# An output projection with seven block products in place of eight

## The chip, the cores and the metric

The kernel runs on one core of a Trainium2 chip. The metric is the device time of one execution in microseconds (us), as the median of several runs. Traces come from the hardware profiler, one execution each. Engines are named as in the profile: PE is TensorE's matmuls, PEld its weight loads, DVE is VectorE, ACT is ScalarE, POOL is GpSimd, SP is SyncE, which issues most transfers.

## The reference

One layer of a streaming encoder, for 1024 prompt frames and 32 sample frames, with D_MODEL = 1024. All inputs are float32.

```python
n = rmsnorm(h, g_mix[l])
z = n @ w_in[l]
...
a_out, s_re, s_im = ssm_branch(u_ssm, ...)      # ends in (y @ w_glu_a) * sigmoid(y @ w_glu_b)
p_out, p_hist = pool_branch(u_pool, ...)
merged = jax.nn.sigmoid(gate_ssm) * a_out + jax.nn.sigmoid(gate_pool) * p_out
h = h + merged @ w_out[l]
n2 = rmsnorm(h, g_ffn[l])
h = h + (jax.nn.silu(n2 @ w_ffn_gate[l]) * (n2 @ w_ffn_up[l])) @ w_ffn_down[l]
...
y = rmsnorm(h, g_final)
```

The change concerns `merged @ w_out[l]`: (1056 x 1024) by (1024 x 1024).

## The kernel before

Activations lie transposed: 8 tiles (KD) of 128 features, each with all T = 1056 frames along the free axis. Every float32 matrix product is made of three products of a rounded type (fp32r): each operand x is split in a high part (x rounded) and a low part (x minus the high part), and high x high, high x low and low x high are added up in PSUM. So each weight slab has a high part, which ScalarE makes (`split`), and a low part, which GpSimd makes (`lo`); each activation tile has a high part by ScalarE and a low part by VectorE.

PSUM has eight banks; `bank_a` and `bank_b` are three each, `aux` the last two. A tile of 1056 results takes three banks with 352 columns each.

Five programs, one per engine, run side by side and wait for each other by semaphores that count up. The order within an engine is the order in which its instructions are written. The helper `tt_` issues all two-operand VectorE instructions, so that they share one line (L1410).

The stages around the change, in order of time:

1. Gated products (tiles T_GLU = 32 to 47; `tile` calls in a loop of four turns on TensorE). For each n of 8, one tile in `bank_a` (y times w_glu_a) and one in `bank_b` (y times w_glu_b). ScalarE's `glu(n)` takes the sigmoid of the second, splits the next weight slab, and makes the high part of merged tile n; VectorE's `merge(n)` multiplies the first with the stored gate, then with the sigmoid, adds the pooled branch (`merged`), and makes the low part. SP loads the stored gate and pooled tile for each n.
2. Output projection (T_OUT = 48 to 55). Eight `tile` calls, one for each 128 output features: 8 blocks of the contraction x 3 terms x 3 banks of 352 columns. Weight slabs of 128 output columns go through `stage` (two slots). The residual x is loaded into `hT` once all gated products are done; VectorE adds the result to `hT` and makes the low part of the scaled tile for the feed-forward (`hg_lo`), ScalarE its high part (`hg_hi`) and its square, GpSimd adds up the squares (`sq_sum`).
3. First tiles of the feed-forward (T_FFN = 56 and on), which take `hg_hi` and `hg_lo`, with the norm's row sums in between (`sum_squares`, `spread_rows`).
4. The rest of the feed-forward already uses seven products in place of eight (Strassen's scheme in Winograd's form) for a pair of 128-wide output tiles: the contraction is halved into two halves of 4 blocks (KH), the frames into two halves of 528 (HALF), and seven products of 4 blocks each, out of sums and differences of quarters, give the four quarters of the result. `pair`, `product`, `pair_high` and `pair_low` do that; a product takes two banks (a couple) with 264 columns each.

## Time and profile before

| | us |
|---|---|
| median of 3 runs | 1277.59 (1275.43 to 1280.33) |
| the profiled execution's own time | 1279.06 |
| its span in the profile | 1277.3 |
| TensorE matmuls busy | 1243.6 |
| VectorE busy | 702.2 |
| ScalarE busy | 408.2 |
| GpSimd busy | 550.1 |
| gated products (stage 1), in the trace | 344.5 to 436.8 |
| output projection (stage 2), in the trace | 436.8 to 528.9 |

The profile is of one execution; its own time lies within the three runs, 1.5 us above their median. Busy times of different engines overlap, so they don't add up to the span. A row of the timeline gives start, duration, engine, line, operation, what it writes and reads, and in brackets the idle time of the engine ahead of it and what ended it. The duration of an instruction that was held up inside the engine includes that.

### The profile page before, as it was taken

The numbers are of one execution on the slowest core, as the hardware profiler recorded it, in microseconds if no ns is written. First come the engines' busy times: TensorE is split into PE (matmuls) and PEld (weight loads), VectorE is DVE, ScalarE is ACT, GpSimd is POOL, SyncE is SP. The second block draws the span as 40 slices with busy tenths as digits, with TensorE's granted clock in tenths as the row PEclk, the third lists the DMA queues.
The fourth block names the chain that finished last, engine by engine and source line by source line (L and its number), as shares of the span: only waits on it lengthen the run. The fifth ranks groups of instructions, "written<-read, shape, count | busy, mean of one in ns | idle before, by whom it ended". The sixth has DMA issues, their size and how long they took to land.

```text
span 1277.3 us, 20030 instructions
## 1 busy us (share of the span) xinstructions
PE 1243.6 (97%) x8606; PEld 1234.9 (97%) x8606; DVE 702.2 (55%) x847; ACT 408.2 (32%) x581; POOL 550.1 (43%) x335
## 2 busy tenths in 40 slices
PE   7999999999999999998899999999999999999997
PEld 7999999999999999998899999999999999999997
DVE  6795798828455633278944343434343434343545
ACT  5623311416122223224342424242424242424431
POOL 2312121201221244424974747474747474747731
PEclk9999999999999999998999999999999999999998
DMA  9369522154254531102112121212121212121103
GB/s 323 93 146 174 117 72 88 43 123 150 71 183 151 174 110 33 50 33 66 34 37 64 36 64 36 64 36 65 35 66 35 66 34 66 35 66 34 66 26 112
DMA packets 126289, 104.69 MB, mean 82 GB/s; under 512 B 9568, under 2 KB 112096, under 8 KB 126208
## 3 DMA queue, kind: packets, MB, share of 16 engines
q1 hardware_dynamic: 125056, 103.46, 27.9%
q8 instruction: 62, 1.02, 0.3%
q10 hardware_dynamic: 1152, 0.06, 0.1%
q14 instruction: 19, 0.16, 0.0%
HBM read 82.80 MB, written 17.43 MB: 78 GB/s over the span
## 4 chain that ended last, share of the span: by engine, by line
PE 86%; DVE 8%; issue 2%; ACT 1%; DMA 1%; POOL 1%; SPq 0%; DVEq 0%; ACTq 0%; POOLq 0%
PE psum L577 32%; PE psum L782 30%; PE psum L818 14%; PE psum L854 4%; DVE S L1410 1%; PE psum L769 1%; PE psum L597 1%; DVE sc_a L1410 1%; DVE low_a L1410 1%; DVE low_b L1410 1%; DMA xs<-in_x_turned 1%; DVE sc_b L1410 1%; PE psum L689 1%; POOL w_lo L1308 1%; PE psum L631 1%
## 5 line engine op out<-in xcount | busy, mean ns | idle before, releaser
L1308 POOL TENSOR_TENSOR w_lo<-stage,w_hi 128x1024 fp32r<-128x1024 f32 (+1 forms) x50 | 121.3, 2427 | 423.0 <-ACT w_hi L916 411.4
L782 PE MATMUL psum<-op_hi,w_hi 128*128 128x264 f32 x1120 | 228.3, 285 | 4.5 <-issue 1.7
L782 PE MATMUL psum<-op_hi,w_lo 128*128 128x264 f32 x1120 | 226.4, 283 | 0.0
L1410 DVE TENSOR_TENSOR hT<-psum,hT 128x1056 f32<-128x1056 f32 (+2 forms) x104 | 113.0, 1087 | 152.0 <-PE psum L818 80.8
L782 PEld LDWEIGHTS psum<-op_hi,w_hi 128*128 128x128 f32 x1120 | 173.4, 189 | 5.0 <-issue 3.5
L782 PEld LDWEIGHTS psum<-op_hi,w_lo 128*128 128x128 f32 x1120 | 173.9, 189 | 0.0
L577 PE MATMUL psum<-x_hi,w_hi 128*128 128x352 f32 x720 | 155.0, 324 | 1.1 <-DVE UP L1410 0.5
L577 PE MATMUL psum<-x_hi,w_lo 128*128 128x352 f32 x720 | 154.2, 323 | 0.0
L577 PE MATMUL psum<-x_lo,w_hi 128*128 128x352 f32 x720 | 154.2, 323 | 0.0
L782 PE MATMUL psum<-low_a,w_hi 128*128 128x264 f32 x720 | 146.3, 285 | 0.0
L577 PEld LDWEIGHTS psum<-x_hi,w_hi 128*128 128x128 f32 x720 | 121.5, 188 | 2.0 <-issue 1.0
L577 PEld LDWEIGHTS psum<-x_lo,w_hi 128*128 128x128 f32 x720 | 121.9, 188 | 0.0
L577 PEld LDWEIGHTS psum<-x_hi,w_lo 128*128 128x128 f32 x720 | 121.9, 188 | 0.0
L916 ACT ACTIVATE w_hi<-stage 128x1024 fp32r<-128x1024 f32 (+1 forms) x48 | 48.3, 1006 | 224.2 <-PE psum L577 206.6
L782 PEld LDWEIGHTS psum<-low_a,w_hi 128*128 128x128 f32 x720 | 111.8, 188 | 0.0
L1346 POOL TENSOR_TENSOR w_lo<-pair_y,w_hi 128x512 fp32r<-128x512 f32 x50 | 71.9, 1444 | 56.1 <-ACT w_hi L1147 55.3
L1346 POOL TENSOR_TENSOR w_lo<-stage,w_hi 128x512 fp32r<-128x512 f32 x50 | 68.0, 1363 | 57.8 <-ACT w_hi L1147 57.1
L818 PE MATMUL psum<-f_hi,w_hi 128*128 128x352 f32 x384 | 82.7, 324 | 0.0
L818 PE MATMUL psum<-f_hi,w_lo 128*128 128x352 f32 x384 | 82.3, 323 | 0.0
L818 PE MATMUL psum<-f_lo,w_hi 128*128 128x352 f32 x384 | 82.3, 323 | 0.0
L782 PE MATMUL psum<-low_b,w_hi 128*128 128x264 f32 x400 | 81.3, 285 | 0.0
L1410 DVE TENSOR_TENSOR part<-psum,part 128x528 f32<-128x528 f32 x20 | 14.0, 701 | 97.8 <-PE psum L782 97.8
(265 smaller groups left out, 2267.6 us busy)
## 6 DMA issues: line engine op xcount, KB each, us to landing
stage<-in_w_in SPq DMA_DIRECT2D x22, 512.0 KB, 4.6
stage<-in_w_ffn_up SPq DMA_DIRECT2D x14, 512.0 KB, 3.8
stage<-in_w_ffn_down SPq DMA_DIRECT2D x12, 512.0 KB, 4.1
pair_y<-in_w_ffn_gate SPq DMA_DIRECT2D x12, 512.0 KB, 5.0
stage<-in_w_ffn_gate SPq DMA_DIRECT2D x10, 512.0 KB, 3.7
pair_y<-in_w_ffn_down SPq DMA_DIRECT2D x10, 512.0 KB, 4.5
xs<-in_x_turned SPq DMA_DIRECT2D x8, 528.0 KB, 8.5
mp_scratch<-gate_t SPq DMA_DIRECT2D x8, 528.0 KB, 3.4
```

Of the source, the lines that this page charges most:

```text
L577: mm = pe.matmul(banks[:, b, 0:BLK], w[:, slot, col:col + P], x[:, k, b * BLK:(b + 1) * BLK], start=(i == 0 and step == 0), stop=(i == len ...
L597: mm = pe.matmul(banks[:, b, 0:BLK], w[:, n, k * P:(k + 1) * P], x[:, k, b * BLK:(b + 1) * BLK], start=first, stop=last)
L631: mm = pe.matmul(aux[0:2 * H, q % 2, i * P:(i + 1) * P], BD[:, comp, 4 * q + i, :], CA[:, comp, 4 * q + i, 0:P], start=(comp == 0), stop=( ...
L689: pe.matmul(out, TO[:, 2 * pr + g2, :], U[:, 2 * pr + g2, :], start=True, stop=False)
L769: mm = pe.matmul((bank_b if n % 2 else bank_a)[:, b, 0:BLK], w[:, n // 4, col:col + P], x[:, r, b * BLK:(b + 1) * BLK], start=(r == 0 and ...
L782: mm = pe.matmul(out[:, b, :], w[:, slot, k * P:(k + 1) * P], x[:, b * HB:(b + 1) * HB], start=(first and k == 0 and step == 0), stop=(k = ...
L818: mm = pe.matmul((bank_b if n % 2 else bank_a)[:, b, 0:BLK], w[:, slot, (n % 4) * P:(n % 4 + 1) * P], x[:, r, b * BLK:(b + 1) * BLK], star ...
L854: mm = pe.matmul(out, w[:, n // 4, col:col + P], x[:, r, c0:c0 + c], start=(f == 0 and r == 0 and step == 0), stop=(f == 1 and r == 1 and ...
L916: act.activation(to[:, slot, 0:cols], stage[:, slot, 0:cols], ACT.Copy).then_inc(hi_ready, 1)
L1308: pool.tensor_tensor(to[:, slot, 0:cols], stage[:, slot, 0:cols], hi[:, slot, 0:cols], ALU.subtract).then_inc(lo_ready, 1)
L1346: pool.tensor_tensor(w_lo4[:, slot % 4, :], product_raw(st, i), w_hi4[:, slot % 4, :], ALU.subtract).then_inc(piece_lo, 1)
L1410: return dve.tensor_tensor(out, a, b, op)
```

## The change

The output projection is made with the scheme of stage 4. The eight output tiles make four pairs (OUT_PAIRS). For a pair the weights are four blocks a11, a12, a21, a22 (512 x 128 each), from which GpSimd makes four sums (`out_pieces`) and, for seven products, ScalarE the high parts (`out_high`) and GpSimd the low parts (`out_low`), in four slots. The merged activations are no longer kept as tiles: VectorE writes their quarters and makes the differences T1 to T4 tile by tile in `merge`, ScalarE makes the high parts (`high_piece`, two for each of tiles 0 to 3, five for each of tiles 4 to 7) and VectorE the low parts (`low_piece`), one merge later. The loops over the gated products are written out on TensorE, ScalarE, GpSimd and VectorE.

As the residual is loaded into space that is in use until the gated products are done, the first three results of pair 0 are copied to a buffer (`keep_early` into `early`) and added afterwards (`add_early`). The weights of pair 1 have a buffer of their own (`pair_z`); those of pairs 0, 2 and 3 go through `stage`, one after another. Adding up the squares moves from GpSimd to VectorE (`add_squares`), and squares are written to `rstd_row`. SP waits for `y_lo_ready` ahead of the first stored gate, as buffers lie elsewhere.

TensorE:

```diff
-            pe.wait_ge(lo_ready, S_OUT + 1)
-            tile(T_OUT, bank_a, 0, ALL, x_hi, x_lo, ready=m_lo_ready)
-            with pe.Fori(0, 3) as i:
-                for r, banks in ((1, bank_b), (0, bank_a)):
-                    n = 2 * i + 2 - r
-                    pe.wait_ge(lo_ready, n + (S_OUT + 1))
-                    tile(n + T_OUT, banks, r, ALL, x_hi, x_lo)
-            pe.wait_ge(lo_ready, S_OUT + 8)
-            tile(T_OUT + 7, bank_b, 1, ALL, x_hi, x_lo)
+            def out_product(p, i, q):
+                j, slot, out = ORDER[i], (7 * p + i) % 4, couple(q)
+                pe.wait_ge(out_lo, 7 * p + i + 1)
+                for k in range(KH):
+                    if p == 0:
+                        pe.wait_ge(m_lo_ready, m_count(j, k))
+                    for step, (w, x) in enumerate(((w_hi4, m_high), (w_hi4, m_low), (w_lo4, m_high))):
+                        for b in range(2):
+                            mm = pe.matmul(out[:, b, :], w[:, slot, k * P:(k + 1) * P], x(j, k)[:, b * HB:(b + 1) * HB],
+                                           start=(i in (0, 1, 3) and k == 0 and step == 0), stop=(k == KH - 1 and step == 2),
+                                           skip_group_check=True)
+                mm.then_inc(out_done, 1)
+
+            def out_pair(p, banks):
+                qa, qb, qc = banks
+                if p >= 2:
+                    pe.wait_ge(out_taken, 7 * (p - 1))
+                out_product(p, 0, qb)
+                if p:
+                    pe.wait_ge(out_taken, 7 * p - 3)
+                else:
+                    pe.wait_ge(evac_done, T_GLU + 15)
+                out_product(p, 1, qc)
+                pe.wait_ge(out_taken, 7 * p + 1)
+                out_product(p, 2, qb)
...
+                out_product(p, 3, qa)
+                pe.wait_ge(out_taken, 7 * p + 3)
+                out_product(p, 4, qb)
+                out_product(p, 5, qc)
+                pe.wait_ge(out_taken, 7 * p + 5)
+                out_product(p, 6, qb)
+
+            for p in range(OUT_PAIRS):
+                out_pair(p, (0, 2, 1) if p % 2 else (1, 3, 0))
+            pe.wait_ge(out_taken, 7 * OUT_PAIRS - 1)
             pe.wait_ge(lo_ready, S_FFN + 1)
             tile(T_FFN, bank_a, 0, ALL, hg_hi, hg_lo, ready=hg_lo_ready, between=sum_squares)
```

VectorE:

```diff
                 tt_(b3(glu_a[:, :]), A3, b3(sig_s[:, r, :]), MUL).then_inc(evac_done, 1)
+                if n:
+                    low_parts(n - 1)
                 dve.wait_ge(evac_done, n * 2 + (T_GLU + 1))
                 dve.wait_ge(b_sig, n + 1)
                 tt_(glu_a[:, :], glu_a[:, :], glu_b[:, :], MUL).then_inc(evac_done, 1)
                 dve.wait_ge(evac_done, n * 2 + (T_GLU + 2))
                 dve.wait_ge(mp_in[r], m * 16 + 16)
-                tt_(at_tile(merged, n), glu_a[:, :], pool_t[:, r, :], ADD).then_inc(merged_ready, 1)
-                dve.wait_ge(m_hi_ready, n + 1)
-                tt_(at_tile(x_lo, n), at_tile(merged, n), at_tile(x_hi, n), SUB).then_inc(m_lo_ready, 1)
+                k, base = n % KH, KH + 3 * (n - KH)
+                for h, j in enumerate((B11, T3) if n < KH else (B21, B22)):
+                    cols = slice(h * HALF, (h + 1) * HALF)
+                    ins = tt_(m_raw(j, k), glu_a[:, cols], pool_t[:, r, cols], ADD)
+                ins.then_inc(merged_ready, 1)
+                dve.wait_ge(merged_ready, n + 1)
+                if n < KH:
+                    tt_(t1_raw[:, k, :], m_raw(T3, k), m_raw(B11, k), SUB).then_inc(m_sum_ready, 1)
+                    dve.wait_ge(m_sum_ready, n + 1)
+                else:
+                    tt_(m_raw(T2, k), m_raw(B22, k), t1_raw[:, k, :], SUB).then_inc(m_sum_ready, 1)
+                    dve.wait_ge(m_sum_ready, base + 1)
+                    tt_(m_raw(T4, k), m_raw(B21, k), m_raw(T2, k), SUB).then_inc(m_sum_ready, 1)
+                    tt_(m_raw(T3, k), m_raw(B22, k), m_raw(T3, k), SUB).then_inc(m_sum_ready, 1)
+                    dve.wait_ge(m_sum_ready, base + 3)
...
+            for n in range(KD):
+                merge(n, n // 2, n % 2)
+            low_parts(KD - 1)
...
+            def keep_early(i, bank):
+                dve.wait_ge(out_done, i + 1)
+                dve.tensor_copy(b2(out_early(i)), couple(bank)).then_inc(out_taken, 1)
...
+            for i, bank in enumerate((3, 0, 3)):
+                keep_early(i, bank)
+            dve.wait_ge(xt_in[0], 16)
+            out_add(0, 3, C11, 1)
+            add_early(0, C11)
...
+            for p in range(1, OUT_PAIRS):
+                qa, qb, qc = (0, 2, 1) if p % 2 else (1, 3, 0)
+                dve.wait_ge(xt_in[2 * p], 16)
+                out_add(p, 0, C11, qb)
+                dve.wait_ge(out_taken, 7 * p)
+                low_tile(2 * p - 2)
+                dve.wait_ge(xt_in[2 * p + 1], 16)
+                out_add(p, 1, C22, qc)
+                add_squares(2 * p - 2)
+                out_add(p, 2, C12, qb)
+                low_tile(2 * p - 1)
+                out_add(p, 3, C11, qa)
+                add_squares(2 * p - 1)
+                out_add(p, 4, C22, qb)
+                out_add(p, 5, C12, qc)
+                out_add(p, 6, C21, qb)
+            dve.wait_ge(out_taken, 7 * OUT_PAIRS)
+            for n in (KD - 2, KD - 1):
+                low_tile(n)
+                add_squares(n)
```

GpSimd, ScalarE and SP:

```diff
+            def out_pieces(p):
+                a11, a12, a21, a22 = [out_part(p, m, h) for m in range(2) for h in range(2)]
...
+                pool.tensor_tensor(out_sum[:, :], a21, a22, ALU.add).then_inc(out_sums, 1)
+                if p > 1:
+                    out_low(p, 1)
+                pool.wait_ge(out_sums, 4 * p + 1)
+                pool.tensor_tensor(sum2, out_sum[:, :], a11, ALU.subtract).then_inc(out_sums, 1)
+                for i in (2,) if p > 1 else (0, 1):
+                    out_low(p, i)
+                pool.wait_ge(out_sums, 4 * p + 2)
+                pool.wait_ge(out_lo, 7 * p + 1)
+                pool.tensor_tensor(a11, a11, a21, ALU.subtract).then_inc(out_sums, 1)
+                for i in (3,) if p > 1 else (2, 3):
+                    out_low(p, i)
+                pool.wait_ge(out_lo, 7 * p + 4)
+                pool.tensor_tensor(a12, a12, sum2, ALU.subtract).then_inc(out_sums, 1)
...
+            for i in (4, 5, 6):
+                out_high(0, i)
+            for p in range(1, OUT_PAIRS):
+                for i in range(4):
+                    out_high(p, i)
+                normal_tile(2 * p - 2)
+                out_high(p, 4)
+                normal_tile(2 * p - 1)
+                for i in (5, 6):
+                    out_high(p, i)
+            split(S_FFN, 0, landed(S_FFN), None, freed=7 * OUT_PAIRS - 2)
+            normal_tile(KD - 2)
...
+            load_out(0)
+            load_out(1)
+            sp.wait_ge(tile_done, T_OUT)
+            for k in range(KD // 2):
+                load_residual(k)
+            load_out(2)
+            for k in range(KD // 2, KD):
+                load_residual(k)
+            load_out(3)
```

`out_high(p, i)` waits until the product four before it is done; in pair 0, products 0 and 1 until the second tile of n = 6 is done and products 2 and 3 until that of n = 7. `normal_tile(n)` makes the high part of tile n and then its square, which waits for the square sum of tile n - 2. `load_out(0)` waits for the last weight slab of the gated products to be split, `load_out(1)` for the first step of `merge(7)`, and `load_out(2)` and `load_out(3)` for low parts 5 and 6 of pairs 0 and 2.

## Rows read from the trace of the kernel before

**Rows 1.** The page, part 4: the chain that ended last, by engine.

```profile
PE 86%; DVE 8%; issue 2%; ACT 1%; DMA 1%; POOL 1%; SPq 0%; DVEq 0%; ACTq 0%; POOLq 0%
```

**Rows 2.** Busy time by window: stretch, its length, engines' busy us (instructions), clock, DMA.

```profile
344.00:437.00 93.00, 92.48 (x578) 92.49 (x579) 49.98 (x30) 22.85 (x23) 20.33 (x9) 1.00 0.45 150
437.00:529.00 92.00, 92.00 (x577) 92.00 (x576) 30.33 (x17) 25.45 (x24) 40.05 (x14) 1.00 0.30 99
...
701.00:742.00 41.00, 41.00 (x339) 41.00 (x338) 15.74 (x18) 17.00 (x30) 28.53 (x20) 1.00 0.17 52
```

**Rows 3.** Timeline of TensorE: first matmuls of projection and feed-forward; start, duration us.

```profile
436.78 0.64 PE L577 MATMUL psum<-x_hi,w_hi 128*128 128x352 f32 x3
...
528.94 0.64 PE L577 MATMUL psum<-hg_hi,w_hi 128*128 128x352 f32 x3
```

**Rows 4.** The chain that ended last, in order of time: start, us, what.

```profile
701.01 40.86 PE psum L782 x336
```

**Rows 5.** Timeline of VectorE: 528-wide instructions of the feed-forward.

```profile
638.75 0.70 DVE L1909 COPY gs<-psum 128x528 f32<-128x528 f32 x1
...
672.81 0.71 DVE L1410 TENSOR_TENSOR gs<-part,rstd_row 128x528 f32<-128x528 f32 x1 [2.92 <-ACT part L1165]
673.44 0.70 DVE L1410 TENSOR_TENSOR gs<-gs,rstd_row 128x528 f32<-128x528 f32 x1
```

**Rows 6.** Timelines of GpSimd and VectorE in the gated products.

```profile
416.05 2.50 POOL L1308 TENSOR_TENSOR w_lo<-stage,w_hi 128x1024 fp32r<-128x1024 f32 x1 [9.02 <-ACT w_hi L916]
422.19 1.25 DVE L1410 TENSOR_TENSOR glu_a<-psum,sig_s 128x1056 f32<-128x1056 f32 x1
438.07 1.26 DVE L1410 TENSOR_TENSOR glu_a<-glu_a,glu_b 128x1056 f32<-128x1056 f32 x1 [3.13 <-ACT glu_b L1066]
```

**Rows 7.** Timeline of SP's queue: the first loads of w_out.

```profile
420.55 1.06 SPq L382 DMA_DIRECT2D stage<-in_w_out  x2
```

**Rows 8.** Transfers issued from 418 to 436 us: count, KB each, median us to landing.

```profile
stage<-in_w_out SPq DMA_DIRECT2D x2, 512.0 KB, 6.5
```

**Rows 9.** Timelines of VectorE and GpSimd in the feed-forward, with both at work.

```profile
633.80 1.82 DVE L1410 TENSOR_TENSOR gs<-part,rstd_row 128x528 f32<-128x528 f32 x1 [0.68 <-ACT part L1165]
635.55 1.80 DVE L1410 TENSOR_TENSOR gs<-gs,rstd_row 128x528 f32<-128x528 f32 x1
...
633.77 1.29 POOL L1359 TENSOR_TENSOR stage<-stage 128x512 f32<-128x512 f32 x1
635.02 1.76 POOL L1346 TENSOR_TENSOR w_lo<-sum,w_hi 128x512 fp32r<-128x512 f32 x1
638.68 1.30 POOL L1346 TENSOR_TENSOR w_lo<-a8pow,w_hi 128x512 fp32r<-128x512 f32 x1 [1.90 <-ACT w_hi L1147]
```

**Rows 10.** Busy time by window, as in rows 2; the clock is third from last.

```profile
590.00:592.00 2.00, 2.00 (x8) 2.00 (x8) 0.65 (x1) 2.00 (x3) 0.00 (x0) 0.50 0.34 102
```

**Rows 11.** Timeline of TensorE after a wait in the feed-forward.

```profile
589.54 1.25 PE L769 MATMUL psum<-f_hi,w_hi 128*128 128x352 f32 x3 [2.05 <-DVE f_lo L1410]
...
592.98 0.64 PE L769 MATMUL psum<-f_lo,w_hi 128*128 128x352 f32 x3
```

**Rows 12.** Timeline of TensorE at the start of the kernel.

```profile
7.28 2.10 PE L597 MATMUL psum<-x_hi,w_hi 128*128 128x352 f32 x6 [7.28 <-ACT w_hi L927]
...
12.58 1.12 PE L597 MATMUL psum<-x_lo,w_hi 128*128 128x352 f32 x6
```

**Rows 13.** Timelines of GpSimd and TensorE at the last square sum.

```profile
532.70 3.49 POOL L1328 TENSOR_TENSOR sq_sum<-sq_sum,sq 128x1056 f32<-128x1056 f32 x1
536.24 0.39 PE L722 MATMUL psum<-zeros,ones 128*128 128x9 f32 x2
```

**Rows 14.** Transfers issued from 474 to 500 us: count, KB each, median us to landing.

```profile
stage<-in_w_out SPq DMA_DIRECT2D x2, 512.0 KB, 4.1
stage<-in_w_ffn_gate SPq DMA_DIRECT2D x1, 512.0 KB, 3.5
```

**Rows 15.** Timeline of ScalarE: a high part of 1024 columns.

```profile
543.20 1.06 ACT L916 ACTIVATE w_hi<-stage 128x1024 fp32r<-128x1024 f32 x1 [10.61 <-PE psum L577]
```

More of the change, by code:

```diff
@@ L709, in _ @@
             pe.wait_ge(y_lo_ready, KS)
-            with pe.Fori(0, 4) as m:
+            for m in range(4):
                 for r in range(2):
@@ L910, in _, with split @@
         def _(act):
[L911 removed]
+            def split(s, slot, landed, done, cols=SLAB, to=w_hi, freed=None):
                 act.wait_ge(stage_in[slot], landed)
+                if freed is not None:
+                    act.wait_ge(out_done, freed)
                 if done is not None:
@@ L1330, in _ @@
+            for p in range(OUT_PAIRS):
+                out_pieces(p)
+            for s in range(S_FFN, S_DOWN + 2):
                 lo(s, s % 2)
```

216 lines of the change are left out of this document (168 added, 48 removed).

## The prediction

> **What bounds the kernel now.** I read the chain that ended last first, then the busy time by stage, then the instructions of the stage that is changed. 86% of the chain is TensorE's own work [rows 1]. By stage: from 344 to 437 us (the gated products) it works 92.48 us of 93.00, and from 437 to 529 us (the output projection) 92.00 of 92.00, at a granted clock of 1.00 [rows 2]. So in this stage nothing but the number and length of matmuls sets the time, and a saving there arrives in full, as long as the engines that feed TensorE go on keeping up. In the same two windows VectorE is busy 49.98 and 30.33 us and GpSimd 20.33 and 40.05 us [rows 2]: there is room on average. The question is where the new work falls.
>
> **The matmuls.** Before: 8 tiles x 8 blocks x 3 terms x 3 banks = 576 matmuls of 352 columns. Their first starts at 436.78 and the feed-forward's first at 528.94 [rows 3]: 92.16 us, 0.160 each. After: 4 pairs x 7 products x 4 blocks x 3 terms x 2 banks = 672 matmuls of 264 columns. That form exists in the feed-forward stage, where two products of seven, 336 matmuls, took 40.86 us [rows 4]: 0.1216 each, 2.92 us for a product, 20.4 for a pair. 672 x 0.1216 = 81.7 us. Term 1: **-10.5 us**.
>
> **The loops that are unrolled** cost nothing: the window from 344 to 437 us holds all turns of the old loop, and its idle is 0.5 us in all [rows 2]. The Trainium skill (Runtime: NRT & Kernel Launch, Instruction fetch mechanics) has it that a taken branch can stall on fetching instructions, "why kernels prefer full unrolling where possible"; by that rule the change would also gain at each turn, but it gives no price for a loop, and this trace shows nothing to gain.
>
> **The start of pair 0** is the step that decides. TensorE leaves the gated products at 436.78 [rows 3]. Products 0 and 1 use pieces made from tiles 0 to 3 and are ready; they end at 436.78 + 2 x 2.92 = 442.6. Product 2 accumulates in the banks of product 0, so it waits for the copy that puts product 0 aside (`keep_early(0)`). That copy is a VectorE instruction, and in VectorE's order it stands behind everything of `merge(7)` and behind the five `low_piece` of tile 7. So I add up VectorE's queue.
>
> Prices: a 128x528 subtraction or addition out of SBUF takes 0.71 us and the next starts 0.63 later; a 528-wide copy out of PSUM takes 0.70 [rows 5]. A 1056-wide one takes 1.25 or 1.26 [rows 6].
>
> Starting point: before, VectorE starts the first step of tile 6 (`glu_a` out of PSUM) at 422.19, some 2.5 us after TensorE finished that product (three products of 36 x 0.160 = 5.76 us ahead of 436.78: 419.5 and 0.2 of drain) [rows 3, 6]. After, merge 5 ends with two half additions and three differences where it had one addition and one subtraction that waited for ScalarE; its first addition waits for GpSimd's weight pass (416.05 to 418.55 [rows 6]), then 1.3 + 2.1 + 0.3 for the waits between gives about 422.3: no change.
>
> From there, in us: tile 6: `glu_a` 1.2, five low pieces of tile 5 3.4, product with the gate 1.26, two halves 1.35, three differences 2.1: 9.3. Tile 7: the same, 9.3. Then five low pieces of tile 7, 3.4, and the copy, 0.7. Sum 22.7: 445.0. One wait on the way is fixed: the gate product of tile 7 cannot start before 438.07, when ScalarE's sigmoid is done [rows 6], and 1.26 + 1.35 + 2.1 + 3.4 + 0.7 and a short wait behind it give 446.9. So even alone VectorE is late: 446.9 - 442.6 = 4.3 us. That is the lower bound of this wait.
>
> It is not alone. GpSimd now makes the weight sums and low weights of pair 0 in just this stretch. The two loads of w_out leave at about 420.55, as before, and landed 6.5 us later there [rows 7, 8], so from about 427 GpSimd has the sums 1 and 2, low weights 0 and 1, sum 3 (five instructions); after ScalarE's two high parts behind the last sigmoid (438.1) low weights 2 and 3 and sum 4 (three); and low weights 4 and 5 while VectorE is at its last low pieces (two). What happens when both want SBUF stands in [rows 9]: VectorE's subtraction starts at 633.80 against a GpSimd instruction of 633.77, takes 1.82 instead of 0.71, and the next starts 1.75 after it; GpSimd's next takes 1.76 instead of 1.30 (638.68). They take turns, one instruction each: a pair of them costs 1.75, of which VectorE alone would need 0.63 to 0.71, so a turn of GpSimd costs VectorE 1.08. A copy out of PSUM doesn't suffer, and GpSimd doesn't from it: 0.70 at 638.75 beside that 1.30 [rows 5, 9]. From 422.3 VectorE has no idle time to absorb the turns, but for those that fall ahead of 438.07, and by the sum above it is behind that already once five turns are in. Ten turns: 422.3 + 22.7 + 10.8 = 455.8; nine, if the load lands late: 454.7. TensorE has waited since 442.6: 12.1 to 13.2 us. I take 13.0 since the waits between dependent instructions come on top. Term 2: **+13.0 us** (4.3 to 14).
>
> The Trainium skill (SBUF — State Buffer, SBUF: two separate sides) speaks against the change here: for a VectorE operation with two SBUF inputs and a GpSimd operation the port pair is an exclusive lock, and the loser blocks for the whole instruction. By that rule a turn would cost the full 1.30 of GpSimd's instruction, ten of them 13.0, and the term would be some 2 us larger; the rows have a turn at 1.08, and they are what I use.
>
> **What the wait does to the clock.** After 2.05 us of idle TensorE starts at 589.54 at half clock (granted 0.50, 1.2 GHz [rows 10]): from 589.54 to 592.98 it does 12 matmuls of 352 columns, 0.287 each where 0.160 is normal, a loss of 1.5 us [rows 11]. At the very start, after 7.28 us of idle, the first 18 take 5.30 us instead of 2.88: 2.4 lost [rows 12]. A wait of 13 us is longer than both; I take the middle. Term 3: **+2.0 us** (1.5 to 2.5).
>
> **Pairs 0 to 2 after that** run at TensorE's pace. Per pair GpSimd has four sums and seven low weights, 11 x 1.30 = 14.3, and VectorE's two low tiles and two square sums take about 4.9 us of turns from it: 19.2 of 20.4. ScalarE works four products ahead. The square sums, which cost GpSimd 3.49 each before [rows 13], move to VectorE at 1.26, beside TensorE. Pair 1's weights have their own buffer and land by 445; the residual tiles are asked for at 437 and first wanted about 463.
>
> **Pair 3's weights** go where pair 2's are, so their load waits for low weights 5 and 6 of pair 2, and the high part of 5 stands on ScalarE behind the square of tile 3, which waits for a square sum on VectorE. Counted from pair 2's start: product 1 ends at 5.8, its addition, a turn and the square sum take 0.7, 1.1 and 1.2: 8.8; the square 1.1: 9.9; high part, low weight 5 with a part of a turn, low weight 6: 12.0 and 13.3; landed 4.1 later [rows 14]: 17.4. Then sum, low, sum, low, sum, low, sum, low, 8 x 1.30 = 10.4, with three turns of VectorE (3.2) and waits for ScalarE of up to 2.5: 31.0 to 33.5 against 20.4 + 4 x 2.92 = 32.1 at which product 4 wants it. Term 4: **+1.3 us** (0 to 2.5), the middle, as no row is nearer to one end.
>
> **The entry into the feed-forward.** Its first slab needs the buffer of pair 3: after low weight 4 another low weight with a turn (2.4), the load 3.5 [rows 14] and issue 0.4, the high part 1.06 [rows 15], the low part 2.5 [rows 6]: 9.9; TensorE has three products, 8.8. Term 5: **+1.0 us** (0 to 1.8). The square sums are wanted after five blocks, 7.2 us in; they are done about 7 us after the last product, and before they were as tight (GpSimd done at 536.19, TensorE at 536.24 [rows 13]): 0. From there all is as before.
>
> **Sum**: -10.5 + 13.0 + 2.0 + 1.3 + 1.0 = +6.8. The profiled execution took 1279.06 us (span 1277.3), 1.5 above the median of 1277.59; the sum gives 1285.9 from the one and 1284.4 from the other. I predict **1285**.
>
> **Rivals.** (a) *VectorE alone sets the wait.* GpSimd's instructions fall into gaps of VectorE, or come after the copy: term 2 is 4.3, the clock costs some 1.5: -10.5 + 4.3 + 1.5 + 0 to 2.3 = -4.7 to -2.4, 1273 to 1276, no slower than before. It decides once at most three of the ten turns are real: 13.2 - 7 x 1.08 = 5.6, and the sum is below nothing. Against it: the load lands at 427, when VectorE has 20 us of queue. For it: before, GpSimd is idle for 9.02 us between two weight passes here and VectorE for 3.13 ahead of each gate product [rows 6]. (b) *The wait is covered whole*, and the block saving arrives: 1267. That needs the copy ahead of the low pieces, and the code has it behind. (c) *GpSimd becomes the bound of pairs 1 to 3.* At 19.2 of 20.4 us a pair, 0.11 more per instruction is enough; at 22 us a pair it is 1.6 x 3 = 5 more: 1290. For it: in [rows 9] GpSimd's instructions take 1.76 under contention. Against it: the feed-forward runs the same load with 41.00 busy of 41.00 [rows 2].
>
> **How the numbers follow.** Chances: forecast 0.60 (own range 1281 to 1288), (a) 0.18, (b) 0.06, (c) 0.16. A measurement of this kernel can tell about 0.5% from no change, 6.4 us: below 1271.2 is faster, above 1284.0 slower. The forecast lies on that edge: 0.33 of its 0.60 above, 0.27 within. (c) is all above: slower 0.49. (a) adds 0.15 within and 0.03 below: same 0.42, faster 0.03 + 0.06 = 0.09. The range 1273 to 1291 leaves out (b), the lower part of (a) and the upper part of (c).
>
> **What would show it.** Matmuls of the projection 0.1216 apart, 672 of them; an idle time of TensorE of 12 to 14 us ahead of the third product, with the 528-wide copy on VectorE as its releaser; half clock for 3 to 5 us behind it; alternate VectorE and GpSimd instructions of 1.7 us between 427 and 456; waits of 0 to 2.5 us on GpSimd's low weights in pair 3. The prediction is wrong if the copy comes by 448, or if TensorE waits inside pairs 1 and 2.

## The result, and the profile after

The changed kernel takes 1282.85 us in the median of 8 runs (1282.14 to 1283.66); the kernel before, run beside it, 1278.22 (1275.43 to 1282.56, 8 runs). The ratio is 1.0032, with a 95% interval of 1.0019 to 1.0045: 4.6 us (0.36%) slower by the medians, 3.8 by the spans of the profiled executions (1281.1 against 1277.3). Forecast were +6.8 and 1285. Each ratio below is to the kernel before, run beside the kernel in question.

The chain that ended last, by engine, answers to [rows 1]; VectorE's share of it has grown from 8 to 11%:

```profile
PE 85%; DVE 11%; ACT 1%; issue 1%; DMA 1%; POOL 0%; SPq 0%; DVEq 0%; ACTq 0%
```

The busy time by window (stretch, its length, busy us of TensorE, its weight loads, VectorE, ScalarE and GpSimd with instructions, clock, DMA share, GB/s) answers to [rows 2]:

```profile
344.00:437.00 93.00, 92.48 (x578) 92.51 (x579) 66.40 (x62) 29.94 (x40) 26.68 (x13) 1.00 0.46 151
437.00:529.00 92.00, 81.36 (x652) 80.97 (x651) 55.36 (x57) 33.23 (x45) 62.80 (x40) 0.94 0.29 93
701.00:742.00 41.00, 41.00 (x332) 41.00 (x331) 15.57 (x16) 15.82 (x28) 25.90 (x19) 1.00 0.18 53
```

In the gated products nothing has moved for TensorE: 92.48 us of 93.00, as before, with 16.4 us more of VectorE beside it. In the projection TensorE had 92.00 of 92.00 and has 81.36, at a clock of 0.94. The later feed-forward (third row) is as it was. The time has gone into idling, and the timeline of TensorE says where (start, duration, in brackets the idle time before and what ended it):

```profile
436.79 0.65 PE L834 MATMUL psum<-m_early,w_hi 128*128 128x264 f32 x4
...
452.63 1.25 PE L834 MATMUL psum<-m_rest,w_hi 128*128 128x264 f32 x4 [9.84 <-DVE early L2072]
...
457.49 0.64 PE L834 MATMUL psum<-m_rest,w_hi 128*128 128x264 f32 x4
...
522.62 0.73 PE L834 MATMUL psum<-m_rest,w_hi 128*128 128x264 f32 x4 [0.80 <-DVE hT L1612]
...
531.45 1.12 PE L660 MATMUL psum<-hg,w_hi 128*128 128x352 f32 x6
...
539.55 0.39 PE L805 MATMUL psum<-zeros,ones 128*128 128x9 f32 x2 [0.73 <-DVE out_sq L1612]
...
592.85 1.25 PE L885 MATMUL psum<-f_hi,w_hi 128*128 128x352 f32 x3 [2.62 <-DVE f_lo L1612]
```

The first and the fifth answer to [rows 3]: the stage takes 531.45 - 436.79 = 94.66 us where it took 92.16. Product 2 of pair 0 starts at 452.63, 10.0 us after product 1 is through, released by the copy that puts product 0 aside. It takes 457.49 - 452.63 = 4.86 us in place of 2.92, most of it at half clock. Then 22 products run without a gap to product 4 of pair 3, which is 0.87 late. In sum: 672 x 0.1216 = 81.7, + 10.0 + 1.94 + 0.87 = 94.5 of the 94.66. Behind the stage a wait for the square sums takes 0.73: the matmuls that [rows 13] have at 536.24 start at 539.55, 3.3 us later. The wait at [rows 11] has grown from 2.05 to 2.62, and this costs nothing: it ends at 592.85 where it ended at 589.54, again 3.3 us later. VectorE's `f_lo` sets its end, and TensorE only came to it sooner, as the matmuls just ahead of it ran at full clock and not, as before, at half. Behind that wait half clock lasts longer (108 matmuls take 19.30 us in place of 19.05). That makes 3.6 of the 3.8 us by which the spans differ; the last 0.2 I can't place.

### The profile page after: what moved, and what is told of

It is laid out like the page before. It is cut to its first block, busy times and chain, and to the rows that moved or that the text cites. A ratio compares the mean times of both kernels' runs of the same rounds, so it can differ in the third digit from the quotient of the medians.

```text
span 1281.1 us, 20325 instructions
## 1 busy us (share of the span) xinstructions
PE 1237.4 (97%) x8702; PEld 1228.0 (96%) x8702; DVE 748.8 (58%) x921; ACT 425.4 (33%) x621; POOL 578.3 (45%) x364
## 4 chain that ended last, share of the span: by engine, by line
PE 85%; DVE 11%; ACT 1%; issue 1%; DMA 1%; POOL 0%; SPq 0%; DVEq 0%; ACTq 0%
PE psum L898 30%; PE psum L660 25%; PE psum L934 14%; PE psum L834 6%; PE psum L970 4%; PE psum L885 2%; DVE S L1612 1%; PE psum L680 1%; DVE sc_a L1612 1%; DVE low_a L1612 1%; DVE low_b L1612 1%; DVE m_rest_raw L1612 1%; DVE sc_b L1612 1%; DMA xs<-in_x_turned 1%; PE psum L772 1%
## 5 line engine op out<-in xcount | busy, mean ns | idle before, releaser
L1479 POOL TENSOR_TENSOR w_lo<-stage,w_hi 128x1024 fp32r<-128x1024 f32 (+1 forms) x42 | 102.8, 2449 | 361.6 <-ACT w_hi L1034 350.1
L1612 DVE TENSOR_TENSOR hT<-psum,hT 128x1056 f32<-128x1056 f32 (+3 forms) x121 | 120.7, 997 | 137.8 <-PE psum L934 80.8
L660 PE MATMUL psum<-x_hi,w_hi 128*128 128x352 f32 x528 | 113.9, 324 | 1.1 <-DVE UP L1612 0.6
L660 PE MATMUL psum<-x_hi,w_lo 128*128 128x352 f32 x528 | 113.1, 323 | 0.0
L660 PE MATMUL psum<-x_lo,w_hi 128*128 128x352 f32 x528 | 113.1, 323 | 0.0
L1034 ACT ACTIVATE w_hi<-stage 128x1024 fp32r<-128x1024 f32 (+1 forms) x40 | 39.8, 995 | 166.4 <-PE psum L660 150.5
L660 PEld LDWEIGHTS psum<-x_hi,w_hi 128*128 128x128 f32 x528 | 89.0, 188 | 2.1 <-issue 1.0
L660 PEld LDWEIGHTS psum<-x_lo,w_hi 128*128 128x128 f32 x528 | 89.5, 188 | 0.0
L660 PEld LDWEIGHTS psum<-x_hi,w_lo 128*128 128x128 f32 x528 | 89.4, 188 | 0.0
```

The lines of the kernel that those rows point to most:

```text
L660: mm = pe.matmul(banks[:, b, 0:BLK], w[:, slot, col:col + P], x[:, k, b * BLK:(b + 1) * BLK], start=(i == 0 and step == 0), stop=(i == len ...
L1034: act.activation(to[:, slot, 0:cols], stage[:, slot, 0:cols], ACT.Copy).then_inc(hi_ready, 1)
L1479: pool.tensor_tensor(to[:, slot, 0:cols], stage[:, slot, 0:cols], hi[:, slot, 0:cols], ALU.subtract).then_inc(lo_ready, 1)
L1612: return dve.tensor_tensor(out, a, b, op)
```

## The experiments

The theory (theory 1): what the change costs is one queue. The copy that frees PSUM stands at the end of VectorE's queue, and that queue is long because VectorE and GpSimd take turns at SBUF in just this stretch. The rivals: VectorE alone sets the wait; putting results aside, or staging pair 1's weights apart, is what matters; the order in pair 3 and at the entry to the feed-forward is what matters.

**Who makes the copy.** e1_keep_act has ScalarE put the first two results aside, behind its high parts 2 and 3 of pair 0, in a part of `early` that is free by then; VectorE keeps the third.

```diff
+                if n == KD - 1:
+                    for i, bank in ((0, 3), (1, 0)):
+                        act.wait_ge(out_done, i + 1)
+                        act.activation(b2(out_early(i)), couple(bank), ACT.Copy).then_inc(out_taken, 1)
...
-            for i, bank in enumerate((3, 0, 3)):
-                keep_early(i, bank)
+            keep_early(2, 3)
```

> The copies that put the first two products of pair 0 aside are made by ScalarE, which is idle from 439.1 to 445.6 us in the trace of after, in a part of the buffer that is free by then (the pooled tile of n = 6); VectorE keeps the third copy alone. Theory 1 (TensorE's 9.8 us ahead of the third product are VectorE's queue, behind which the copy stands): the third product starts at once at about 443, runs three of its four blocks and then waits for VectorE's low piece of the last one, made at 448.4 in the trace of after: an idle time of 3 to 4.5 us in place of 9.8, a half-clock stretch that is shorter or gone (0 to 1.5 us lost in place of 1.9), together 6.4 to 8 us less than after: 1275 to 1276.5. Theory 2 (the third product would have waited as long for something else, its weights or the low pieces): idle time 8 us or more and no change beyond 2 us, 1281 to 1283.

Measured: 1276.08 us (1273.93 to 1277.9), ratio 0.9978 [0.9969, 0.9988]: faster than the kernel before. Timelines of ScalarE and TensorE in this kernel:

```profile
439.76 0.61 ACT L1218 ACTIVATE early<-psum 128x528 f32<-128x528 f32 x1 [0.82 <-PE psum L834]
442.68 0.61 ACT L1218 ACTIVATE early<-psum 128x528 f32<-128x528 f32 x1 [2.31 <-PE psum L834]
...
448.37 0.75 PE L834 MATMUL psum<-m_rest,w_hi 128*128 128x264 f32 x4 [3.53 <-DVE m_rest L1616]
```

The copies run as soon as the products end, ScalarE having been idle ahead of both. The wait falls from 9.84 to 3.53 us, and its releaser is another one now: product 2 starts at once, runs three of its four blocks, and then waits for the low piece of tile 7 that it reads and that VectorE makes late. The copy was the last of the queue, not the whole of it. The half clock did not get shorter with the wait, as had been expected: it is most of the 2.1 us of "rest" in the table below, beside 2.4 in the changed kernel.

**What the turns cost.** e2_narrow lets GpSimd make the sums and low weights of pair 0 on 16 of their 512 columns, so that its instructions hardly hold VectorE up. The rest of those weights is left out, and ScalarE's high parts of pair 0 are taken from the blocks without their sums; the matmuls are all there. e3_both does this together with e1_keep_act.

```diff
+                n = 16 if p == 0 else PIECE
-                pool.tensor_tensor(w_lo4[:, c % 4, :], out_raw(p, i), w_hi4[:, c % 4, :], ALU.subtract).then_inc(out_lo, 1)
+                pool.tensor_tensor(w_lo4[:, c % 4, 0:n], out_raw(p, i)[:, 0:n], w_hi4[:, c % 4, 0:n], ALU.subtract).then_inc(out_lo, 1)
...
-                pool.tensor_tensor(out_sum[:, :], a21, a22, ALU.add).then_inc(out_sums, 1)
+                pool.tensor_tensor(out_sum[:, 0:n], a21, a22, ALU.add).then_inc(out_sums, 1)
```

> GpSimd's sums and low weights of pair 0 are made for 16 of 512 columns only, and no sums are used for its products, so that pair 0 has wrong weights; everything else is as in after, VectorE's queue among it. Theory 1 (GpSimd's turns are in VectorE's queue, 8 of them at 1.0 us in the trace of after): VectorE's instructions from 427 to 452 take their 0.7 us each, the copy comes at about 447.5 in place of 451.9, bounded by the sigmoid of the last tile, and TensorE's wait falls from 9.8 to 4.5 to 5.5 us; total 4.5 to 6 less than after: 1277 to 1278.5. Theory 2 (VectorE alone sets the wait): wait 9 to 10 us, 1282 to 1283.

> Both edits together, copies on ScalarE and GpSimd's work of pair 0 on 16 columns (pair 0 has wrong weights). Theory 1: VectorE makes the last low piece of the first difference at about 443.5 to 444.5, before TensorE comes to that block at 444.9: no wait over 0.5 us, clock at full, and of the 10.5 us that the fewer matmuls save all arrives but the 0.9 us in pair 3, the 0.7 at the square sums and some tenths behind: 1269 to 1272, faster than before. Theory 2 (another wait takes the place of this one): over 3 us of idle time in pair 0 are left and the total is over 1274.

Measured: e2_narrow 1276.96 us (1275.68 to 1281.62), ratio 0.9995 [0.9981, 1.0008]; e3_both 1271.34 (1270.91 to 1272.82), ratio 0.9943 [0.9926, 0.9959]. Timelines of VectorE and TensorE in e2_narrow:

```profile
437.99 1.26 DVE L1616 TENSOR_TENSOR glu_a<-glu_a,glu_b 128x1056 f32<-128x1056 f32 x1 [2.37 <-ACT glu_b L1211]
...
440.67 0.71 DVE L1616 TENSOR_TENSOR m_rest_raw<-m_rest_raw,t_raw 128x528 f32<-128x528 f32 x1
...
445.90 1.31 DVE L2076 COPY early<-psum 128x528 f32<-128x528 f32 x2
...
446.65 1.25 PE L836 MATMUL psum<-m_rest,w_hi 128*128 128x264 f32 x4 [4.02 <-DVE early L2076]
```

and TensorE's in e3_both:

```profile
445.17 0.75 PE L836 MATMUL psum<-m_rest,w_hi 128*128 128x264 f32 x4 [0.38 <-DVE m_rest L1620]
```

Without the turns the copy starts at 445.90 and not at 451.88, and VectorE even has 2.37 us of idle time ahead of the gate product. The wait is 4.02, under the 4.5 to 5.5 expected and near the prediction's lower bound of 4.3, by the same sum. So the wait is two parts, one of 4 us that VectorE's own work behind ScalarE's last sigmoid sets and one of 6 us from GpSimd. With the copies moved and the turns gone (e3_both) TensorE waits 0.38 us in this place. Neither is the whole, and the two overlap: moving the copies takes away 6.3 us of the wait, taking away the turns 5.8, both together 9.5 and not 12.1, since the turns also delay the low pieces for which e1_keep_act waits.

**What putting aside is worth.** e5_no_keep adds the results of pair 0 straight to the residual, as in the other pairs.

```diff
-            for i, bank in enumerate((3, 0, 3)):
-                keep_early(i, bank)
             dve.wait_ge(xt_in[0], 16)
+            out_add(0, 0, C11, 3)
...
-            add_early(0, C11)
```

> The three results of pair 0 are not put aside: VectorE adds them to the residual at once, as in pairs 1 to 3, after waiting for the residual tile; the three late additions go. Theory 1 (VectorE comes to the copy at 451.9, and the residual, asked for at 437.9, is there by then): the first addition starts where the copy did, at 451.5 to 452.5, TensorE's wait is 9.5 to 10.3 us, and the total is that of after within 1 us, 1282 to 1283.5: putting aside buys nothing here. Theory 2 (the residual lands after 453, behind the weights of pair 1): the wait grows to 12 us or more and the total by 2 or more, 1285 and up.

Measured: 1282.85 us (1280.79 to 1283.4), ratio 1.0030 [1.0018, 1.0043], the changed kernel's own median. Timelines of VectorE and TensorE:

```profile
452.93 1.31 DVE L1610 TENSOR_TENSOR hT<-psum,hT 128x528 f32<-128x528 f32 x2
...
453.68 1.25 PE L834 MATMUL psum<-m_rest,w_hi 128*128 128x264 f32 x4 [9.82 <-DVE hT L1610]
```

An addition stands where the copy stood and releases TensorE after the same idle time (the stage starts 1.1 us later in this profile). The residual's tiles are there by then: putting results aside, which was to spare VectorE a wait for them, gains nothing here, as VectorE's queue reaches past their arrival.

**What the separate staging is worth.** e6_one_stage takes pair 1's weights through the buffer of the other pairs, loaded once pair 0's have been read.

```diff
-                    elif p == 1:
-                        sp.wait_ge(evac_done, T_GLU + 15)
...
-                        sp.wait_ge(out_lo, 20 + m)
-                    dst = pair_z if p == 1 else pair_x
+                        sp.wait_ge(out_lo, 7 * p - 1 + m)
+                    dst = pair_x
```

> Pair 1's weights go through the same buffer as those of the other pairs, after pair 0's. Theory 1 (a load of 4.1 us and GpSimd's eight instructions fit beside one pair's 20.4 us of matmuls, all but just): waits of 0 to 1 us ahead of product 4 of pairs 1 and 2, as pair 3 has it in after: total 0.3 to 1.8 more than after, 1283.2 to 1284.7. Theory 2 (a pair whose weights wait for the pair before starts late by the load and the first sum and low part): 4 us or more, 1287 and up. If TensorE's long wait ahead of the third product hides it all, 0.

Measured: 1283.17 us (1282.44 to 1284.24), ratio 1.0039 [1.0026, 1.0052], 0.3 above the changed kernel's median, within the intervals of both. TensorE's waits in the stage are the same two (9.85 and 0.65 us). While pair 0 itself waits 10 us, an early load for pair 1 buys nothing that these runs can tell.

**The order in pair 3 and behind it.** e4_order puts ScalarE's high parts 5 and 6 of a pair ahead of the square of its second tile, and VectorE's last two square sums each ahead of a low tile.

```diff
             def normal_tile(n):
...
-                square_tile(n)
...
                 normal_tile(2 * p - 1)
                 for i in (5, 6):
                     out_high(p, i)
+                square_tile(2 * p - 1)
...
             for n in (KD - 2, KD - 1):
-                low_tile(n)
                 add_squares(n)
+                low_tile(n)
```

> Two orders are changed: ScalarE makes the high parts of weights 5 and 6 of a pair ahead of the square of the pair before's second tile (in after the square waits for a square sum and holds them up), and VectorE makes the last two square sums ahead of the two low tiles. Theory 1 (the 0.8 us ahead of product 4 of pair 3 is the late load of its weights, and the 0.7 us ahead of the row sums of squares is VectorE blocked by GpSimd's last weight pass): pair 3's load leaves about 2.5 us earlier, both waits are gone or under 0.2, total 1.0 to 1.6 us less than after: 1281.2 to 1282. Theory 2 (the wait in pair 3 is VectorE's additions, as the profile names it): the 0.8 us stays; total 1282 to 1283.

Measured: 1279.3 us (1278.52 to 1282.58), ratio 1.0012 [1.0000, 1.0023]. The wait ahead of product 4 of pair 3 and the one for the square sums are gone; of the stage's waits one is left:

```profile
452.77 1.25 PE L834 MATMUL psum<-m_rest,w_hi 128*128 128x264 f32 x4 [9.84 <-DVE early L2075]
```

By the medians it is 3.5 us less than the changed kernel, by the spans 1.2 (1279.9 against 1281.1). Only the second has rows behind it; the intervals of the two ratios overlap at 1.002, so I take 1.2 us as shown and the rest as not.

**Both orders together.** e7_keep_order is e1_keep_act with e4_order.

> e1 and e4 together: the first two copies on ScalarE, and both orders changed. If the waits are independent, the gains add: e1's 1276.1 less 1.0 to 1.6: 1274.5 to 1275.1, 0.25 to 0.35% under before. If the earlier load of pair 3 or the square sums meet another wait once pair 0 is shorter: 1275.5 to 1276.5.

Measured: 1273.37 us (1271.43 to 1275.81), ratio 0.9960 [0.9948, 0.9973]. It beats both kernels. The median lies under the 1274.5 to 1275.1 expected; the part of that which is not the stage's is taken up below the table. What is left of the wait:

```profile
448.15 1.25 PE L834 MATMUL psum<-m_rest,w_hi 128*128 128x264 f32 x4 [3.52 <-DVE m_rest L1619]
```

**The low pieces in the order in which they are wanted.** Product 2 needs only the low pieces of T2. e8_defer is e7_keep_order with the T2 piece of tile 6 ahead of the gate product of tile 7, that of tile 7 right behind its differences, and the eight others after them.

```diff
-                if n:
+                if n == KD - 1:
+                    low_piece(T2, 2)
+                elif n:
                     low_parts(n - 1)
...
-            low_parts(KD - 1)
+            low_piece(T2, 3)
+            for j in M_SECOND[1:]:
+                for k in (2, 3):
+                    low_piece(j, k)
```

> e7, and of the low pieces of tile 6 only that of the first difference is made ahead of the gate product of tile 7; the four others follow the last low piece of the first difference, which TensorE waits for in e1. Theory 1 (VectorE's queue up to that piece sets the wait): the queue loses four instructions and one or two turns, the gate product starts at the sigmoid (438.0) in place of 440.9, the piece is ready at 445.2 to 446.2 in place of 448.4, the wait falls from 3.5 to 0.5 to 1.5 us, with little or no half clock: 2.5 to 4 us less than e7, 1270.5 to 1272.5, 0.45 to 0.6% under before. Theory 2 (the deferred pieces or GpSimd's turns, which then fall on other instructions, take it back): wait over 2.5 us or a new wait ahead of products 3 to 5, and less than 1.5 us gained.

Measured: 1279.69 us (1279.16 to 1282.43), ratio 1.0011 [1.0002, 1.0020], 6 us worse than e7_keep_order. Timelines of TensorE and VectorE:

```profile
446.60 0.76 PE L838 MATMUL psum<-m_rest,w_hi 128*128 128x264 f32 x4 [1.74 <-DVE m_rest L1623]
457.55 1.25 PE L838 MATMUL psum<-m_rest,w_hi 128*128 128x264 f32 x4 [5.49 <-DVE early L2088]
...
445.84 7.67 DVE L1623 TENSOR_TENSOR m_rest<-m_rest_raw,m_rest 128x528 fp32r<-128x528 f32 x7
453.43 3.45 DVE L1623 TENSOR_TENSOR m_last<-m_last_raw,m_last 128x528 fp32r<-128x528 f32 x2
456.80 0.69 DVE L2088 COPY early<-psum 128x528 f32<-128x528 f32 x1
```

The wait inside product 2 is halved, as wanted. But the third copy, still VectorE's, now stands behind eight pieces more: the mistake of the change again, now ahead of product 4. Theory 2 had a new wait ahead of products 3 to 5; that it would cost more than was gained neither theory had. e9_third_act gives that copy to ScalarE too, and VectorE adds the result of product 4 ahead of those that were put aside.

```diff
             for i in (4, 5, 6):
                 out_high(0, i)
+            act.wait_ge(out_done, 3)
+            act.activation(b2(out_early(2)), couple(3), ACT.Copy).then_inc(out_taken, 1)
...
-            keep_early(2, 3)
...
-            add_early(0, C11)
             dve.wait_ge(xt_in[1], 16)
             out_add(0, 4, C22, 3)
+            add_early(0, C11)
```

> The kernel of e8_defer with one step moved: the third result of the first pair is put aside by ScalarE too, after its high part of weight 6 and as soon as product 2 is done, into the room of the gate product, and VectorE's additions of pair 0 take the PSUM results of products 3 and 4 ahead of the two that were put aside. Theory 1 (e8 lost only through the place of the third copy, which stood on VectorE behind eight deferred low pieces): the wait of 5.5 us ahead of product 4 and its half clock go, the 1.7 us ahead of product 2 stays, and the low pieces made late stay ahead of their products, since VectorE makes one in about 1.1 us and a product takes 2.9; the span falls by 5.5 + 1.9 = 7.4 us against e8's 1277.4: 1270, and 3.5 below e7's median of 1273.4, near 1270 to 1271. Theory 2 (the deferred pieces themselves come too late, and the copy's place only hid that): new waits ahead of products 3 to 6 with low pieces or PSUM additions as releasers, 3 to 5 us in all: 1273 to 1276.

Measured: 1273.3 us (1272.67 to 1274.48), ratio 0.9955 [0.9943, 0.9967]. Timelines of TensorE and VectorE:

```profile
446.38 0.76 PE L838 MATMUL psum<-m_rest,w_hi 128*128 128x264 f32 x4 [1.74 <-DVE m_rest L1625]
458.06 0.75 PE L838 MATMUL psum<-m_last,w_hi 128*128 128x264 f32 x4 [1.91 <-DVE hT L1625]
...
453.25 3.52 DVE L1625 TENSOR_TENSOR m_last<-m_last_raw,m_last 128x528 fp32r<-128x528 f32 x2
456.69 1.31 DVE L1625 TENSOR_TENSOR hT<-psum,hT 128x528 f32<-128x528 f32 x2
```

The 5.5 us are gone, and with them the cause named for e8_defer is shown: product 4 waits for the copy, and not for the additions whose order changed. But 1.91 us and a half clock came back two products on, so the span fell by 4.7 and not by 7.4, and the median is no better than that of e7_keep_order: theory 1 of that run had the copy right and missed the next in the queue. The addition that frees product 6's banks stands behind the two pieces of that product. e10_adds_first turns them round.

```diff
-            for j in M_SECOND[1:]:
+            for j in M_SECOND[1:4]:
...
             out_add(0, 3, C11, 1)
             dve.wait_ge(xt_in[1], 16)
             out_add(0, 4, C22, 3)
+            low_piece(T4, 2)
+            low_piece(T4, 3)
             add_early(0, C11)
```

> The kernel of e9_third_act with VectorE's two additions of PSUM results (products 3 and 4 of pair 0) ahead of the last two low pieces, those of product 6, in place of behind them. In e9_third_act TensorE waits 1.91 us ahead of product 6, with the addition of product 4 as the releaser, and then works at half clock from about 458.1 to 462. Theory 1 (that wait is only VectorE's order: product 4 is done at about 453.2, its addition could end by 454.6, and product 6 is wanted at 456.15 with its third and fourth pieces 1.5 and 2.2 us later): the wait and its half clock go, 1.9 + 1.8 = 3.7 us: span 1272.7 - 3.7 = 1269.0, median 1269 to 1270. Theory 2 (VectorE has no time left in this stretch, whatever its order): the wait moves to the low pieces of product 6, which under turns with GpSimd end at 458, or to a later addition: 1 to 2 us and a half clock, 1272 to 1274, no better than e7_keep_order.

Measured: 1271.14 us (1269.39 to 1272.08), ratio 0.9940 [0.9925, 0.9954], span 1267.6: by its median the fastest of all that compute the whole, though above the 1269 to 1270 expected, and its interval touches those of e7_keep_order and e9_third_act. Timelines of TensorE and VectorE:

```profile
446.56 0.76 PE L838 MATMUL psum<-m_rest,w_hi 128*128 128x264 f32 x4 [1.74 <-DVE m_rest L1625]
...
453.44 1.31 DVE L1625 TENSOR_TENSOR hT<-psum,hT 128x528 f32<-128x528 f32 x2
454.67 2.41 DVE L1625 TENSOR_TENSOR m_last<-m_last_raw,m_last 128x528 fp32r<-128x528 f32 x2
```

One wait of 1.74 us is left in the stage, inside product 2. The table sets the profiles side by side. Start and end are the first matmuls of the projection and of the feed-forward on TensorE's timeline; "over" is their distance less 81.7 us of matmuls; "waits" are the idle times that the timeline gives in between; the rest is half clock, and 0.1 to 0.2 us for each restart.

| kernel | start | end | over | waits | rest |
|---|---|---|---|---|---|
| after | 436.79 | 531.45 | 13.0 | 10.6 | 2.4 |
| e5_no_keep | 437.87 | 533.28 | 13.7 | 10.5 | 3.2 |
| e6_one_stage | 437.44 | 532.80 | 13.7 | 10.5 | 3.2 |
| e4_order | 436.94 | 531.32 | 12.7 | 9.8 | 2.9 |
| e8_defer | 436.67 | 529.16 | 10.8 | 7.2 | 3.6 |
| e2_narrow | 436.64 | 526.30 | 8.0 | 4.7 | 3.3 |
| e1_keep_act | 436.65 | 525.66 | 7.3 | 5.2 | 2.1 |
| e7_keep_order | 436.43 | 524.27 | 6.1 | 3.5 | 2.6 |
| e9_third_act | 436.44 | 523.85 | 5.7 | 3.7 | 2.0 |
| e3_both | 436.60 | 520.89 | 2.6 | 1.9 | 0.7 |
| e10_adds_first | 436.63 | 520.33 | 2.0 | 1.7 | 0.3 |

The matmul saving of 10.5 us is there in every row; what a kernel keeps of it is what the last two columns leave.

The spans hold something else as well. Behind the wait of [rows 11], 2.05 us in the kernel before and 2.3 to 2.7 in the others, TensorE's granted clock was at half for a while in the profiles of before, after, e1_keep_act, e3_both, e4_order, e8_defer and e9_third_act, and stayed at 1.00 in those of e2_narrow, e5_no_keep, e6_one_stage, e7_keep_order and e10_adds_first. It is worth some 1.5 us (from the end of that wait to TensorE's next one are 29.6 us in e9_third_act and 28.1 in e10_adds_first), and I see no edit that it follows. So of the 3.3 us between the spans of e1_keep_act and e7_keep_order (1274.5 and 1271.2) only 1.2 are the stage's, and of the 5.1 between e9_third_act and e10_adds_first 3.7, which is what theory 1 had for them. The profiled execution of e9_third_act is also the slowest and that of e10_adds_first the fastest of its six: by the medians the second gains 2.2.

## Why the prediction was right, step by step

The range of 1273 to 1291 holds the kernel before's own time too, so that the result lies in it says little; the place, the releaser and the size of the waits say more.

**The matmuls** (term 1, -10.5): as worked out. From 457.49 to 521.75, when product 4 of pair 3 was due, are 22 products of 2.92 us.

**The start of pair 0** (term 2, +13.0 forecast, 10.0 measured): the right place, the right releaser, the right mechanism, and 3 us too much: the copy came at 451.88 and TensorE was idle for 9.84 us, not for the 12 to 14 named as a sign. VectorE's and GpSimd's timelines of the kernel after show which factors were off:

```profile
421.95 1.26 DVE L1612 TENSOR_TENSOR glu_a<-psum,sig_s 128x1056 f32<-128x1056 f32 x1
...
430.39 1.68 DVE L1612 TENSOR_TENSOR m_rest_raw<-m_rest_raw,t_raw 128x528 f32<-128x528 f32 x1
432.10 1.68 DVE L1612 TENSOR_TENSOR m_last_raw<-m_rest_raw 128x528 f32<-128x528 f32 x1
433.71 1.80 DVE L1612 TENSOR_TENSOR m_rest_raw<-m_rest_raw 128x528 f32<-128x528 f32 x1
435.54 1.26 DVE L1612 TENSOR_TENSOR glu_a<-psum,sig_s 128x1056 f32<-128x1056 f32 x1
...
451.88 1.31 DVE L2072 COPY early<-psum 128x528 f32<-128x528 f32 x2
...
431.46 1.75 POOL L1497 TENSOR_TENSOR w_lo<-stage,w_hi 128x512 fp32r<-128x512 f32 x1
433.18 1.76 POOL L1497 TENSOR_TENSOR w_lo<-out_sum,w_hi 128x512 fp32r<-128x512 f32 x1
434.90 1.76 POOL L1519 TENSOR_TENSOR stage<-stage 128x512 f32<-128x512 f32 x1
...
449.55 3.53 POOL L1497 TENSOR_TENSOR w_lo<-stage,w_hi 128x512 fp32r<-128x512 f32 x2 [5.16 <-ACT w_hi L1198]
```

From `glu_a` of tile 6 to the end of the first copy are 452.57 - 421.95 = 30.6 us: 22.4 of VectorE's own work (22.7 in the prediction, and 422.3 for its start) and 8.2 of turns. The turns were put at ten of 1.08. Ten GpSimd instructions did fall into the stretch, as counted, but eight cost a turn, of 1.03: the sum at 434.90 gave way to a difference and then ran beside `glu_a` of tile 7, which reads PSUM and takes its usual 1.26, and the second of the two at 449.55 ran beside the copy out of PSUM. The two turns that were not paid are 2.2 us, the price of the other eight 0.4, the start and VectorE's own work 0.3 each. The prediction itself had read from [rows 9] that a copy out of PSUM is not held up; the step that failed is that it did not apply this to its own list, in which three instructions that read PSUM stand. The Trainium skill (SBUF — State Buffer, SBUF: two separate sides) has an exclusive lock between a VectorE operation with two SBUF inputs and a GpSimd operation that reads SBUF: whichever starts first holds the ports for its whole instruction, and the other fully blocks. That it names two SBUF inputs agrees with the rows, in which the instructions that read PSUM keep their time; a turn of the full 1.29 us that GpSimd's instruction takes alone [rows 9] does not: the rows have 1.03. By that rule the term would have been further off.

**The half clock** (term 3, +2.0): 1.94. That it comes so near is luck: the term is the middle between two starts, and the last section shows that the loss does not go by the length of the wait. The window of product 2 and that of the 22 products behind it (columns as above):

```profile
452.60:457.50 4.90, 4.87 (x25) 4.88 (x26) 0.59 (x1) 0.00 (x0) 0.48 (x1) 0.58 0.40 110
457.50:522.00 64.50, 64.33 (x530) 64.11 (x528) 35.50 (x36) 25.97 (x34) 49.19 (x32) 1.00 0.17 59
```

The second row also speaks against rival (c): GpSimd works 49.2 us of 64.5 for 32 instructions, which makes 16.9 for the eleven of a pair and not 19.2, and TensorE does not wait for it until pair 3. The prediction had VectorE cost it 4.9 us of turns a pair; the rows leave 2.6.

**Pair 3's late weights** (term 4, +1.3): 0.87, in the place named. The prediction's own sum, 31.0 to 33.5 against 32.1, gives a wait of 0 to 1.4 with its middle at 0.7; the 2.5 that it took for the upper end is its allowance for ScalarE, not the wait. The profile puts the wait down to VectorE's addition (`hT`), which ended at 522.57. The other instruction that fits is GpSimd's low weight 4, the first of the three that start at 520.30, held up by a low tile on VectorE and done at 522.47:

```profile
518.99 0.70 DVE L1612 TENSOR_TENSOR hT<-psum,hT 128x528 f32<-128x528 f32 x1
519.61 1.73 DVE L2057 SCALAR_TENSOR_TENSOR hg<-hT,gains,hg 128x1056 fp32r<-128x1056 f32 x1
521.86 0.71 DVE L1612 TENSOR_TENSOR hT<-psum,hT 128x528 f32<-128x528 f32 x1 [0.52 <-PE psum L834]
...
520.30 5.69 POOL L1497 TENSOR_TENSOR w_lo<-stage,w_hi 128x512 fp32r<-128x512 f32 x3
```

In e2_narrow and e1_keep_act, where the same wait is 0.67 and 1.13 us, the profile names GpSimd's `w_lo`, and e4_order, which brings the high parts of weights 5 and 6 forward on ScalarE, removes it. The code settles the rest: product 4 waits for `out_taken` 7p + 3, the addition of product 2, which was through by 519.7 (the first row), and not for the one at 521.86. So it is the weights.

**The entry into the feed-forward** (term 5, +1.0, and 0 for the square sums): the two sizes were the wrong way round. The first slab's low part was done at 531.01, 0.44 ahead of its use; the square sums came 0.73 late, because the sum on VectorE ran into a 1024-wide weight pass:

```profile
533.63 3.45 DVE L1612 TENSOR_TENSOR out_sq<-out_sq,rstd_row 128x1056 f32<-128x1056 f32 x1
...
532.85 3.12 POOL L1479 TENSOR_TENSOR w_lo<-stage,w_hi 128x1024 fp32r<-128x1024 f32 x1 [1.84 <-ACT w_hi L1034]
```

The sum takes 1.26 alone. The prediction charged turns in pair 0 and none to this sum, though [rows 6] show the pass at 2.5 us. In e4_order, which has each of the two last sums ahead of a low tile, this wait is gone.

**The rivals.** (a) was a real part and not the whole: e2_narrow gives its 4 us. (b), a cover for the whole wait, needs the copies on ScalarE and VectorE's queue in the order in which TensorE reads it, and e10_adds_first comes to 1.7 us of it. The errors of the terms, -3.0, -0.1, -0.4 and -0.3, add up to -3.8: 6.8 - 3.8 = 3.0, where the spans have 3.8. The 0.8 between are in no term: 0.3 of small gaps and restarts up to the square sums, the longer half clock in the feed-forward (0.25), and the 0.2 that I can't place.

## What to carry to other kernels

When matmuls are saved where TensorE never waits, look at what the saving needs just before it starts: here 10 us were saved and 10 us paid at the first use, because the instruction that frees PSUM was the last in the queue of a helper that had no idle time there. Put the step that frees a buffer where the queue is empty at that time (ScalarE, idle ahead of both copies), and order a helper's queue by when TensorE reads each result; moving one step moves the wait to the next one in that queue, so count all of them. Where VectorE and GpSimd work side by side as here, charge a turn (1.03 us in these rows, of 528 and 512 columns; the 1056-wide sum beside a 1024-wide pass lost 2.2) for each pair of instructions that both take their inputs from SBUF, and none for those of VectorE that read PSUM.

## What the runs showed of the hardware

TensorE's clock does not follow the length of a wait closely. After 9.84 us of idle the first product lost 1.94 us; with one long wait of 3.5 to 9.9 us the table's rests lie between 2.1 and 3.3, and not in the order of the waits. And the same wait, 1.74 us at the same product, was followed by half clock in e8_defer and not in e9_third_act and e10_adds_first; these are the windows right behind it, first in e8_defer:

```profile
448.00:450.00 2.00, 2.00 (x11) 2.00 (x10) 2.00 (x2) 0.57 (x2) 2.00 (x2) 0.50 0.00 0
```

and in e10_adds_first:

```profile
448.00:450.00 2.00, 2.00 (x19) 2.00 (x18) 2.00 (x2) 1.04 (x3) 2.00 (x2) 1.00 0.00 0
```

0.50 is 1.2 GHz, 1.00 is 2.4 GHz; 11 matmuls in two microseconds against 19. Each is a single profile, and what decided between them stays open, as it does for the wait of [rows 11] in the feed-forward.
